# Broadcasting the bias rows from SBUF instead of from a line in DRAM

## The diff under test

The tensor bias_line, the store into it and the wait for that store are taken out. Each of the eight sets is now written to bias_rows straight from rows in SBUF, with heads as the outermost dimension of both sides, then 128 copies, then 384 elements; before, the 128 copies were outermost and the source was bias_line in DRAM. The releases and the order of the sets are the same.

```diff
--- before.py
+++ after.py
@@ -116,8 +116,6 @@
     ds = bass.ds
 
     x_mid = nc.dram_tensor("x_mid", (P, KD, SEQ), f32)
-
-    bias_line = nc.dram_tensor("bias_line", (HEADS_B, RRW), f32)
 
     bias_rows = nc.dram_tensor("bias_rows", (HEADS_B, P, RRW), f32)
 
@@ -219,7 +217,6 @@
         consts_bias = sem("consts_bias")
         consts_a, consts_b, consts_odd = sem("consts_early"), sem("consts_late"), sem("consts_odd")
         rows_ready = sem("rows_ready")
-        line_stored = sem("line_stored")
         rows_stored, bias_loaded = sem("rows_stored"), sem("bias_loaded")
         stored, x_stored = sem("stored"), sem("x_stored")
         xr_loaded = [sem(f"xr_loaded{c}") for c in range(XE)]
@@ -305,17 +302,13 @@
 
 
             pool.wait_ge(rows_ready, 1)
-            pool.dma_start(bias_line.ap(), rows[:]).then_inc(line_stored, 16)
-            pool.wait_ge(line_stored, 16)
             for k in range(BIAS_SETS):
                 pool.wait_ge(piece_used, 6 + 3 * k)
                 if k > 0:
                     pool.wait_ge(rows_stored, 16 * k)
                 heads = slice(NSA_HEADS + k, HEADS_B, DH) if k < DH else slice(2 * (k - DH), 2 * (k - DH) + 2)
-                n = len(range(HEADS_B)[heads])
-                src = bias_line.ap()[heads].rearrange("h (a n) -> a h n", a=1)
-                pool.dma_start(bias_rows.ap()[heads].rearrange("h p n -> p h n"),
-                               src.to_broadcast([P, n, RRW])).then_inc(rows_stored, 16)
+                src = rows[heads].rearrange("h (a n) -> h a n", a=1)
+                pool.dma_start(bias_rows.ap()[heads], src.to_broadcast([src.shape[0], P, RRW])).then_inc(rows_stored, 16)
 
             def copy_v_dilated(d):
```

## The program it belongs to

```python
for l in range(DEPTH):                       # DEPTH = 2
    h = rmsnorm(x, norm_w[l])
    if l % 2 == 0:
        z = h @ ev_w_in[i]
        ...
        o_a = nsa_attention(q_a, kv_a, g3_a, gate_a, ..., rel_bias)    # 8 heads
        o_b = dilated_attention(q_b, k_b, v_b, rel_bias)               # 3 groups x 4 heads
        mixed = jnp.concatenate([o_a * jax.nn.silu(gate_a), o_b * jax.nn.silu(gate_b)], axis=-1)
        x = x + mixed @ ev_w_out[i]
    else:
        ...                                  # latent attention, no bias table
return rmsnorm(x, final_norm_w)

# in both attentions of the even layer, for a head:
s = s + tab[t5_bucket(dist)]                 # then the masked softmax
```

## The kernel as it stood

| | before |
|---|---|
| median of 3 runs | 1056.14 us (1055.27 to 1057.22) |
| profiled execution: its time / its span | 1056.14 us / 1054.3 us |
| TensorE (PE) busy | 1036.0 us, 98% of the span |
| VectorE / ScalarE / GpSimd busy | 644.0 / 467.1 / 161.0 us |
| chain that ended last | PE 91%, DVE 5%, DMA 2% |
| DMA queue of the weight stream (q1) | 175.32 MB, 51.0% of 16 engines' span |
| GpSimd's DMA queue (q0) | 8.62 MB, 2.4% of 16 engines' span |

### Its profile

One profiled execution on the slowest core, in us unless ns is written; L12 is line 12 of the kernel. 1 busy time (PEld: TensorE's weight loads), 2 busy tenths in 40 slices (PEclk: granted clock), 3 DMA queues, 4 the chain that ended last, 5 costly groups with the idle time before them and its releaser, 6 DMA issues.

```text
span 1054.3 us, 21363 instructions
## 1 busy us (share of the span) xinstructions
PE 1036.0 (98%) x7850; PEld 985.2 (93%) x7850; DVE 644.0 (61%) x1289; ACT 467.1 (44%) x691; POOL 161.0 (15%) x208
## 2 busy tenths in 40 slices
PE   8999999999999999999999999999999999999996
PEld 7788999999998899999999999989999999999995
DVE  7654545454557666666777666565555656556663
ACT  6334434343436554544444443754444444443331
POOL 2200000000000000000665221630000000003332
PEclk9999999999999999999999999999999999999998
DMA  8587655555547744445576655565444444445662
GB/s 268 183 265 242 212 180 170 177 163 179 171 163 241 265 159 154 130 139 181 188 245 234 201 178 180 163 204 175 141 140 155 142 139 139 144 155 175 198 185 80
DMA packets 58715, 189.81 MB, mean 180 GB/s; under 512 B 7648, under 2 KB 12884, under 8 KB 58670
## 3 DMA queue, kind: packets, MB, share of 16 engines
q1 hardware_dynamic: 50462, 175.32, 51.0%
q0 software_dynamic: 2736, 8.62, 2.4%
q10 hardware_dynamic: 5472, 5.25, 1.7%
HBM read 184.94 MB, written 8.16 MB: 183 GB/s over the span
## 4 chain that ended last, share of the span: by engine, by line
PE 91%; DVE 5%; DMA 2%; issue 1%; ACT 1%; SPq 0%; DVEq 0%
PE banks L1237 24%; PE banks L1238 24%; PE banks L1239 24%; PE banks L1284 3%; PE banks L1282 3%; PE banks L1283 3%; DMA raw<-w_stream_dram 2%; PE banks L1347 2%; DVE w_hl L706 2%; PE banks L1392 2%; PE banks L1349 2%; PE banks L1380 1%; PE banks L1393 1%; DVE hL L856 1%; DVE sq L891 1%
## 5 line engine op out<-in xcount | busy, mean ns | idle before, releaser
L706 DVE TENSOR_TENSOR w_hl<-raw,w_hl 128x1024 fp32r<-128x1024 f32 x326 | 409.6, 1262 | 201.3 <-ACT w_hl L431 197.6
L431 ACT ACTIVATE w_hl<-raw 128x1024 fp32r<-128x1024 f32 x326 | 343.0, 1057 | 375.4 <-PE banks L1239 292.9
L1237 PE MATMUL banks<-hH,w_hl 128*128 128x256 f32 x1360 | 393.4, 289 | 1.7 <-DVE w_hl L706 1.7
L1238 PE MATMUL banks<-hL,w_hl 128*128 128x256 f32 x1360 | 385.3, 283 | 0.0
L1239 PE MATMUL banks<-hH,w_hl 128*128 128x256 f32 x1360 | 385.2, 283 | 0.0
L1237 PEld LDWEIGHTS banks<-hH,w_hl 128*128 128x128 f32 x1360 | 261.2, 192 | 3.0 <-issue 2.4
L1238 PEld LDWEIGHTS banks<-hL,w_hl 128*128 128x128 f32 x1360 | 261.4, 192 | 0.4
L1239 PEld LDWEIGHTS banks<-hH,w_hl 128*128 128x128 f32 x1360 | 261.2, 192 | 0.0
L1237 PE MATMUL banks<-mixH,w_hl 128*128 128x256 f32 x448 | 127.6, 285 | 0.7 <-DVE tick L701 0.7
L1238 PE MATMUL banks<-mixL,w_hl 128*128 128x256 f32 x448 | 126.7, 283 | 0.0
L1239 PE MATMUL banks<-mixH,w_hl 128*128 128x256 f32 x448 | 126.7, 283 | 0.0
(11 more groups left out here) (221 smaller groups left out, 1114.8 us busy)
## 6 DMA issues: line engine op xcount, KB each, us to landing
raw<-w_stream_dram SPq DMA_DIRECT2D x326, 512.0 KB, 3.4
bias<-bias_rows ACTq DMA_DIRECT2D x20, 128.0 KB, 2.1
bias_rows<-bias_line POOLq DMA_DIRECT2D x4, 576.0 KB, 5.8
xT<-x_in_dram SPq DMA_DIRECT2D x8, 256.0 KB, 6.5
xr<-x_in_dram ACTq DMA_DIRECT2D x16, 128.0 KB, 4.1
x_mid<-xr POOLq DMA_DIRECT2D x16, 128.0 KB, 3.3
xr<-x_mid POOLq DMA_DIRECT2D x16, 128.0 KB, 2.4
bias_rows<-bias_line POOLq DMA_DIRECT2D x4, 384.0 KB, 5.0
```

Source lines behind the costliest of these rows:

```text
L431: act.activation(wH[:, s], raw[:, s], ACT.Copy).then_inc(hi_split, 1)
L706: dve.tensor_tensor(wL[:, s], raw[:, s], wH[:, s].bitcast(f32), SUB).then_inc(lo_split, 1)
L1237: pe.matmul(out, WH, aH, start=start, stop=False)
L1238: pe.matmul(out, WH, aL, start=False, stop=False)
```

## Forecast, written ahead of the run

The prediction took TensorE to bound the kernel (98% busy, 91% of the chain of waits). Gain 0 us from the removed store and 0 us cost from longer flights summed to 0 us: 1056.5 us, range 1054.3 to 1068.

## On the chip

The kernel now needs 1.3% more time.

The changed kernel takes 1069.3 us (median of 4 runs, 1066.44 to 1070.22) against 1055.7 us: a ratio of 1.0128, with a 95% interval of 1.0096 to 1.016. It is slower by some 13 us; the forecast was no change. All 23 executions of the changed kernel on record lie between 1061.85 and 1075.19 us, none as low as the slowest of the kernel before (1057.82 us). The profiled execution took 1066.44 us, with a span of 1064.7 us, 10.4 us more than the span before.

The account below looks back on a forecast made before the run.

Parts of the forecast that it names:

- The store of the line and its wait are off the path: Bias line's DRAM store: its wait ends near 32 us, the first set goes out at 39.2 us; removing it gains 0 us.
- Each head's 192 KB goes through one engine: Bias sets, heads outermost: one DMA engine a head instead of sixteen, so 16 x 0.8 + 3.4 = 16.2 us a set.
- A set of two heads flies as long as one of three: All eight bias sets: one flight estimate of 16.2 us a set, the eighth going out at 153 us instead of 98.8.
- Only the value copies behind the eighth set can be late: Value copies after the bias sets, first read at 171.8 us: flights up to 18.5 us cost nothing, each further microsecond 7 us.
- The strongest way to slower: Bias sets taking 20 us, by engines shared with weight pieces or slow single-partition reads: TensorE stands about 10 us, time 1066 us.

## Afterwards

### Why the prediction of no change was wrong

The main cause of the 13 us: each of the last four sets reads two neighbouring partitions of SBUF through two DMA engines at once, which slow each other (a packet took 221 to 347 ns, as the median of a set, instead of 178 ns). The sets therefore fly 20.9 us, follow each other without a pause, and hold up the weight pieces that need a share of the same engines: half of the pieces sent between 104 and 190 us took 11.9 us or more to land (3.3 us in the kernel before), four of them on the path 12 to 15 us, and TensorE stood 10.1 us between 130 and 190 us. The forecast was 1056.5 us, the measured time 1069.3 us. With the last four sets reading partitions four apart, everything else as changed, the kernel took 1054.9 us, the time of before.

Point by point:

- *The store of the line and its wait are off the path, so the gain is 0.* Right. The first set went out at 39.33 us, as before at 39.18 us, released by a used weight piece.
- *Each head's 192 KB goes through one engine, so a set flies about 16.2 us.* Right for the sets of three heads, 15.6 us. With heads outermost and the line still in DRAM the flights were 14.6 and 15.0 us, so the dimension order alone makes them, and of the sixteen semaphore increments of a set three came late in a set of three heads, two in a set of two. The Trainium skill's page "DMA: Bandwidth & Descriptors" (on how many engines a transfer gets) lets the outermost size limit the number of engines; these flights agree.
- *A set of two heads flies as long as one of three, 16.2 us.* Wrong, and this is the term that was mis-sized: 20.9 us. The estimate came from reads of DRAM, and the source was now SBUF. The two heads of each such set lie in neighbouring partitions (0 and 1, 2 and 3, and so on), those of a set of three in partitions four apart (8, 12 and 16). The page "SBUF — State Buffer" of the Trainium skill (section on the DMA port swizzle) puts four neighbouring partitions on one port; the packets agree, 178 ns four apart and up to 347 ns side by side.
- *Only the value copies behind the eighth set can be late; flights up to 18.5 us cost nothing.* This is the step that failed. GpSimd's copies of the values into v_cur ended at 169.8 us, 13 us ahead of their first use at 183.0 us. What was late was another transfer, the weight stream, which shares the DMA engines and whose wait the sum put at nothing: it cost 10.1 us. In the kernel before, 29 pieces were sent between 103.7 and 188.6 us, one in 3.0 us, so four buffers last some 12 us (an estimate). Flights of 12 to 15 us, one after another, exceed that. A first one of 14.1 us, which ended at 126.0 us, was still covered: TensorE was busy for all of 112 to 130 us.
- *The strongest way to slower: shared engines or slow reads of single partitions, 1066 us.* The engines were shared, and reads were slow, though of neighbouring partitions and not of single ones. But the price was worked out through the value copies, so it came near the measured 1069.3 us only by luck.

The margin is narrow in both ways. Sets of 15 us in a row cost nothing, from DRAM (1054.8 us) or from partitions four apart (1054.9 us), though in the latter weight pieces took up to 11.3 us to land. Sets of 21 us cost next to nothing when they were sent 34 to 51 us apart instead of 19 to 22 us (1056.6 us). It takes both, slow sets and no pause, to empty the buffers. The tempting repair, sixteen engines for each head with SBUF as the source, made it much worse: 1099.8 us. Then all engines wait for one partition, and a 4608-byte packet took some 2.56 us in the last four sets.

The total rate did not decide it either: a weight piece waits for the slowest of its sixteen shares (of one, fourteen had landed after 4.8 us and two after 15.3 us), so the stream can run dry while the engines together move as much as before: 175 to 189 GB/s in the three stretches from 130 to 190 us, 164 to 184 in the kernel before, which had moved 239 GB/s a little earlier. Not settled: how the two queues take turns on an engine, and why packets from partitions four apart, at the same median of 178 ns, still took 199 to 227 ns on the mean, against 177 to 188 ns from DRAM. Partitions one and four apart were tried, no other distance, and neighbouring partitions were never read into blocks of bias_rows that lie apart.

### What to carry to other kernels

When a small transfer becomes slow, ask first which other transfers need the engines that it holds, and compare their flight with the lead of their buffers; the transfer's own reader may have the larger slack. A broadcast out of SBUF reads a single partition over and over, so choose the partitions that are read at the same time apart from each other, and don't point more engines at one. A transfer that is slow but alone can be hidden; leave a pause behind it so that the buffers fill again.

### What the runs showed of the hardware

- Two engines reading neighbouring partitions: 221 to 347 ns a packet as the median of a set, up to nearly twice the 178 ns of two engines reading partitions four apart. By these rows (an estimate) 4608 bytes in 178 ns are 26 GB/s, two engines at 347 ns together 27 GB/s, and sixteen at 2.56 us together 29 GB/s: more engines on one place took hardly more out of it.
- Sixteen engines reading the partition of one head together: 0.546 us a packet on average over GpSimd's queue against 0.148 us, 2.56 us for a 4608-byte packet of the last four sets, and a kernel 4.2% slower.
- A broadcast with 3 or 2 heads outermost flew about 15 us where 128 copies outermost flew 5 to 6 us. The packets under 512 bytes rose from 7648 to 12270 with it. 4536 of them are packets of 12 bytes in GpSimd's queue, of which the kernel before has none: 546 in each set of three and 588 in each set of two, which is 42 for each of the 13 or 14 engines without a head, if they are spread evenly; the records don't name the engine.
